# A Strassen layer of one Trainium2 kernel: a quarter matrix is loaded later into a shared buffer, and the gate's columns come in pieces twice as wide

## The chip, the cores and the metric

The kernel runs on one core of a Trainium2 chip. A core has a matrix engine (PE, whose weight loads are shown as PEld), a vector engine (DVE), a scalar engine (ACT), a GpSimd engine (POOL) and a sync engine (SP), which here issues all the DMA transfers of the stage that is changed. Each engine works through its own instructions in the order in which the program gives them; semaphores tie them together. The metric is the device time of one execution in microseconds. Before the change it is 2205.21 us, the median of three runs (2203.11 to 2208.18).

## The reference

One block of a transformer-like encoder, 512 rows of 2048 float32 values, batch 1, one layer:

```python
mod = (silu(c) @ w_ada + b_ada)                     # six vectors of 2048: shift, scale, gate, twice
h = rmsnorm(x, g_pre_mix) * (1 + scale_m) + shift_m
y = token_mixer(h, ...)                             # 8 heads of forgetting attention, 4 heads of gated linear attention
x = x + gate_m * rmsnorm(y, g_post_mix)
h = rmsnorm(x, g_pre_mlp) * (1 + scale_f) + shift_f
y = square(relu(h @ w_mlp_in)) @ w_mlp_out          # 2048 -> 8192 -> 2048
x = x + gate_f * rmsnorm(y, g_post_mlp)
```

The change lies in the product `h @ w_mlp_in` and in the computation of `gate_f`, which is done beside it.

## The kernel before

Every float32 matrix product is done as three products of rounded parts (high by high, low by high, high by low; `split_mm`, lines 972 to 976). ACT makes the high part of an operand, `sw_hi`, by a copy that rounds (L1927), and DVE the low part, `sw_lo`, by a subtraction (L2797).

The first MLP product makes the 8192 hidden values in 16 blocks of 512. The first two blocks are plain. The other 14 are done in 28 sub-units, u = 0 to 27, two per block, each of which takes a 2 x 2 split of the weights and of the activations and does seven products instead of eight (Strassen-Winograd). A unit has the weight quarters A11, A21, A22 and A12, each 128 x 8 x 128 values (512 KB), loaded by `load_quarter` into a raw tile `sw_raw`, and one made from them, SUM. The seven steps stand in this order: P1, P7, P6, P2, P5, P4, P3. Each is 24 matmuls of 256 columns. The operand of a step is one raw tile: A11 (P1), A21 overwritten by S_3 (P7), A11 overwritten by S_2 (P6), A12 (P2), SUM (P5), A22 (P4), A12 overwritten by S_4 (P3). The operand parts have three buffers each, so ACT and DVE may prepare step n when PE has finished step n-3.

What DVE does for unit u stands in its `strassen_in` (lines 2832 to 2874): the seven low parts ("lo P1" and so on below), the four sums `sum_1` to `sum_4` (A21 + A22, A11 - A21, SUM - A11, A12 - A11; lines L2768, L2775, L2781, L2787), and two sums of products in PSUM, `make_u3` (L2804), for which P5 waits, and `make_c22` (L2808), for which P3 waits. `sum_1` and `sum_3` are made for the next unit, at the end of this one. Even units also contain `combine` for the hidden block just finished (four instructions), odd units two low parts of that block (`hidden_lo`, L2716). The finished block goes out in two stores of 1792 KB, `store_hidden` (L687), and ACT waits for both before it writes the next block over it (`relu_pair`, L1869).

Beside all this the kernel accumulates `gate_f` on DVE: `gg += c_act[k] * w_ada[k rows, columns]`, in 64 steps `gf_step` of 512 columns each (L2818), two or three in each of the units 1 to 24, each fed by a transfer of 256 KB through one of two buffers `gf_item`. When 512 columns are complete, ACT and DVE split them (`gf_high`, `gf_low`), PE sums them over the partitions (`gf_rows`, two matmuls) and DVE multiplies by `g_post_mlp` (`gf_columns`): parts 0 to 3 in units 7, 13, 19 and 25.

SP's order in unit u is the loop in lines 868 to 893. After lo P7 it issues A11 and A22 of the next unit, then gate items; when `sum_4` is done A21 and two gate items; in odd units the two stores; after lo P3 it issues A12. A22 can be loaded that early since it has two places in turn: tile 2 in even and tile 5 in odd units (`SW_SLOT`, line 452). Everything SP issues here goes on one DMA queue.

Of the kernel before, what the change touches and what calls it, by code (L numbers as in the profile page):

```python
# [37 lines left out]
ALU = mybir.AluOpType  # L38
# [3 lines left out]
P = 128  # L42
KIB = 1024


def build_block(nc, x, c, w_ada, b_ada, g_pre_mix, g_post_mix, w_in, b_fgate, w_gla_a2, b_gla_a2,
# [71 lines left out]
    with ExitStack() as ctx:  # L118
# [103 lines left out]
        t4_lo = at("t4_lo", [P, XQ, HALF], R_G + 24 * KIB, F32R)  # L222
        SW_RAW_AT = (0, 4, 8, 12, 32, 36)
        sw_raw = [at(f"sw_raw{n}", [P, XQ, P], R_C + KIB * SW_RAW_AT[n]) for n in range(6)]
        SW_OP_AT = (24, 40, 16)
        sw_hi = [at(f"sw_hi{n}", [P, XQ, P], R_C + KIB * SW_OP_AT[n], F32R) for n in range(3)]
        sw_lo = [at(f"sw_lo{n}", [P, XQ, P], R_C + KIB * (SW_OP_AT[n] + 4), F32R) for n in range(3)]
        gf_item = [at(f"gf_item{n}", [P, 512], R_B + (28 + 2 * n) * KIB) for n in range(2)]
        gg = at("gg", [P, D], R_GG)
# [221 lines left out]
        A11, A21, A22, SUM, A12 = range(5)  # L451
        SW_SLOT = ((0, 1, 2, 3, 4), (1, 0, 5, 3, 4))
        SW_OPERAND = (A11, A21, A11, A12, SUM, A22, A12)
# [34 lines left out]
        GF_AT = [[] for _ in range(SUBS)]  # L488
        for g in range(4 * GF_ITEMS):
            GF_AT[1 + 3 * g // 8].append(g)  # L490
        GF_PART = {7: 0, 13: 1, 19: 2, 25: 3}

# [108 lines left out]
        gf_row, GF_ROW_0 = rows_in, 16 * 9  # L601
        sw_in, SW_IN_0 = {0: x_in[0], 1: x_in[1], 2: x_in[2], 4: x_in[3], 5: c_in}, 16
        gf_in, GF_IN_0 = [bfg_in, cum_out], 16
# [30 lines left out]
        def _(sp):  # L634
# [60 lines left out]
            def load_gf(g):  # L695
                part, k = divmod(g, GF_ITEMS)
                if g > 1:
                    sp.wait_ge(gf_used, g - 1)
                src = w_ada_t[:, k:k + 1, GATE_F + 512 * part:GATE_F + 512 * part + 512].rearrange("p o n -> p (o n)")
                sp.dma_start(gf_item[g % 2][:, :], src).then_inc(gf_in[g % 2], 16)  # L700
# [167 lines left out]
            for u in range(SUBS):  # L868
                b, following = block_of(u), u + 1 < SUBS
                stored = u % 2 and b - 1 < FBS - 2  # L870
                sp.wait_ge(sw_lo_done, step_end(u, F_P7))
                if following:
                    load_quarter(u + 1, A11)
                    load_quarter(u + 1, A22)
                else:
                    sp.wait_ge(sw_used, step_end(u, F_P7))
                    load_m2(0, B11)
                    load_m2(0, B22)
                for g in GF_AT[u][2:]:
                    load_gf(g)  # L880
                if following:
                    if u - 1 in GF_PART and GF_PART[u - 1] < 3:
                        load_g_post(GF_PART[u - 1] + 1)
                    sp.wait_ge(sw_sum, SW_SUM_0 + sums_of(u, S_4))
                    load_quarter(u + 1, A21)
                    for g in GF_AT[u + 1][:2]:
                        load_gf(g)
                if stored:
                    store_hidden(b - 1, 0)
                    store_hidden(b - 1, 1)  # L890
                if following:
                    sp.wait_ge(sw_lo_done, step_end(u, F_P3))
                    load_quarter(u + 1, A12)
            sp.wait_ge(sw_used, step_end(SUBS - 1, F_P5))
            load_m2(0, B21)
            sp.wait_ge(sw_lo_done, ALL_STEPS)
            sp.wait_ge(gf_used, 4 * GF_ITEMS)
            load_m2(0, B12)
# [575 lines left out]
        def _(act):  # L1474
# [464 lines left out]
            def gf_high(part):  # L1939
                act.wait_ge(gf_used, GF_ITEMS * (part + 1))  # L1940
                if part:
                    act.wait_ge(gf_sum, GF_SUM_0 + part)
                act.activation(gf_hi[:, :], gg[:, part * 512:part * 512 + 512], ACT.Copy).then_inc(gf_hi_done, 1)
# [104 lines left out]
            def split_operand(i):  # L2048
# [3 lines left out]
                if i >= 4:  # L2052
                    act.wait_ge(v_used, i - 3)
                elif i == 0:
                    act.wait_ge(sw_sum, SW_SUM_0 + 4 * SUBS)
                elif i == 1:
                    act.wait_ge(sw_lo_done, step_end(SUBS - 1, F_P5))
                else:
                    act.wait_ge(sw_used, ALL_STEPS - 3 + i)
# [40 lines left out]
        def _(dve):  # L2100
# [709 lines left out]
            def gf_step(g):  # L2810
                part, k = divmod(g, GF_ITEMS)
                dve.wait_ge(gf_in[g % 2], GF_IN_0 + 16 * (g // 2 + 1))
                if g == 0:
                    dve.wait_ge(gf_row, GF_ROW_0 + 16)
                else:
                    dve.wait_ge(gf_used, g)
                columns = gg[:, 512 * part:512 * part + 512]
                dve.scalar_tensor_tensor(columns, gf_item[g % 2][:, :], c_act[:, k:k + 1], columns, ALU.mult, ALU.add)\  # L2818
                    .then_inc(gf_used, 1)
# [12 lines left out]
            def strassen_in(u):  # L2832
# [19 lines left out]
                if u == 0:  # L2852
                    x_low(3)
                for g in GF_AT[u][1:2]:
                    gf_step(g)
# [4 lines left out]
                split_lo_step(n0 + F_P4)  # L2860
                for g in GF_AT[u][2:]:
                    gf_step(g)
                if u == SUBS - 2:
# [5 lines left out]
                if u + 1 < SUBS:  # L2869
                    sum_1(u + 1)  # L2870
                    sum_3(u + 1)
# [329 lines left out]
```

## Time and profile before

| | |
|---|---|
| median of three runs | 2205.21 us |
| the profiled execution | 2205.21 us |
| its span in the trace | 2203.4 us |
| PE busy | 2126.2 us, 96% |
| DVE busy | 1771.2 us, 80% |
| ACT busy | 967.0 us, 44% |
| mean granted clock of PE | 0.993 |
| the 28 sub-units | 960 to 1570 us of the span, about 610 us |

Busy time of PE is modelled: its matmuls overlap, so a busy share of 96% does not say that it runs at its peak. Engine rows of a timeline give start, duration, engine, line, operation and tiles; where an engine sat idle before an instruction, the row ends with that time and with who ended it. Successive rows of one engine may overlap by about 0.1 us in the trace, so the time an instruction costs in a chain is read from start to start.

### The profile page before, as it was taken

What the parts mean: (1) busy time and instruction counts of PE and PEld (TensorE: products, weight loads), DVE (VectorE), ACT (ScalarE), POOL (GpSimd) and SP (SyncE); (2) the same over time, 40 slices, a digit from 0 to 9 for tenths busy, and PEclk for the clock granted to TensorE, in tenths of its full rate; (3) what the DMA queues carried; (4) which work ended last, traced back from release to release, by engine and by line L of the source; (5) the groups of instructions that cost most, each with busy time, mean ns of one, the idle gap of its engine ahead of it and who ended that gap; (6) DMA issues with size and microseconds to landing.
All of it is one profiled execution on the core that took longest, in us unless ns stands there. A gap on an engine that the chain in (4) does not pass through costs nothing.

```text
span 2203.4 us, 31915 instructions
## 1 busy us (share of the span) xinstructions
PE 2126.2 (96%) x11815; PEld 1823.4 (83%) x11815; DVE 1771.2 (80%) x1963; ACT 967.0 (44%) x1222; POOL 348.3 (16%) x202
## 2 busy tenths in 40 slices
PE   6999999999999999799999999999999999999998
PEld 4688888787777888689999999999888888888886
DVE  7987667677787527688888878887889899898988
ACT  5353343342334225254555455545644434444443
POOL 1000000000000001400000000000035445463644
PEclk9999999999999999999999999999999999999999
DMA  9967647655543444247766676666464765567764
GB/s 362 355 213 241 214 150 243 209 169 157 172 149 122 154 170 153 91 140 229 234 198 197 214 248 194 198 226 208 132 233 156 243 228 180 183 235 240 251 211 171
DMA packets 320735, 444.74 MB, mean 202 GB/s; under 512 B 19854, under 2 KB 184018, under 8 KB 314970
## 3 DMA queue, kind: packets, MB, share of 16 engines
q1 hardware_dynamic: 320354, 442.87, 60.5%
q8 instruction: 87, 1.43, 0.3%
q14 instruction: 46, 0.37, 0.0%
q10 hardware_dynamic: 248, 0.08, 0.0%
HBM read 383.10 MB, written 59.79 MB: 201 GB/s over the span
## 4 chain that ended last, share of the span: by engine, by line
PE 76%; DVE 9%; DMA 6%; issue 4%; ACT 2%; DVEq 1%; POOL 1%; SPq 1%; ACTq 0%; POOLq 0%
PE pair L974 24%; PE pair L976 23%; PE pair L975 23%; DMA sw_raw<-in_w_mlp_in 4%; DVE sw_lo L2797 3%; DMA am_item<-in_w_ada 1%; DMA hid_scratch<-hid_r 1%; PE pair L1197 1%; ACT sw_hi L1927 1%; PE pair L1081 1%; PE pair L1055 1%; DVE sw_raw L2768 1%; DVE gg L2818 1%; DVEq L2706 1%; SPq L757 0%
## 5 line engine op out<-in xcount | busy, mean ns | idle before, releaser
L974 PE MATMUL pair<-in_hi,w_hi 128*128 128x512 f32 (+1 forms) x832 | 341.6, 411 | 12.5 <-DVE w_lo L2113 9.4
L974 PE MATMUL pair<-v_op,hid_r 128*128 128x512 f32 x896 | 349.1, 390 | 2.6 <-issue 1.2
L976 PE MATMUL pair<-v_op,hid_r 128*128 128x512 f32 x896 | 348.6, 389 | 0.0
L975 PE MATMUL pair<-v_op,hid_r 128*128 128x512 f32 x896 | 348.6, 389 | 0.0
L2893 DVE TENSOR_TENSOR v_op<-v_raw,v_op 128x1024 fp32r<-128x1024 f32 x192 | 295.4, 1560 | 57.6 <-ACT v_op L2060 56.5
L2060 ACT ACTIVATE v_op<-v_raw 128x1024 fp32r<-128x1024 f32 x192 | 203.3, 1061 | 276.4 <-PE pair L976 268.0
L976 PE MATMUL pair<-in_hi,w_lo 128*128 128x512 f32 (+1 forms) x832 | 323.2, 389 | 0.0
L975 PE MATMUL pair<-in_lo,w_hi 128*128 128x512 f32 (+1 forms) x832 | 322.1, 387 | 0.0
L2797 DVE TENSOR_TENSOR sw_lo<-sw_raw,sw_hi 128x1024 fp32r<-128x1024 f32 x196 | 238.0, 1219 | 87.5 <-ACT sw_hi L1927 87.2
L1927 ACT ACTIVATE sw_hi<-sw_raw 128x1024 fp32r<-128x1024 f32 x196 | 207.7, 1060 | 213.4 <-PE pair L976 161.6
L3159 POOL TENSOR_TENSOR v_sum<-v_raw,v_raw 128x512 f32<-128x512 f32 x60 | 149.2, 2514 | 950.2 <-DVE v_raw L2908 950.2
L974 PE MATMUL pair<-in_hi,sw_hi 128*128 128x256 f32 x896 | 258.3, 288 | 29.8 <-DVE pair L2808 27.6
L975 PE MATMUL pair<-in_lo,sw_hi 128*128 128x256 f32 x896 | 256.1, 286 | 0.0
L976 PE MATMUL pair<-in_hi,sw_lo 128*128 128x256 f32 x896 | 255.9, 286 | 0.0
L2105 DVE TENSOR_TENSOR w_lo<-w_raw,w_hi 128x1536 fp32r<-128x1536 f32 (+2 forms) x78 | 137.1, 1758 | 87.6 <-ACT w_hi L1479 86.9
L974 PEld LDWEIGHTS pair<-in_hi,sw_hi 128*128 128x128 f32 x896 | 174.4, 195 | 33.8 <-issue 33.3
L974 PEld LDWEIGHTS pair<-v_op,hid_r 128*128 128x128 f32 x896 | 168.2, 188 | 39.5 <-issue 4.1
L976 PEld LDWEIGHTS pair<-v_op,hid_r 128*128 128x128 f32 x896 | 168.2, 188 | 35.0
L975 PEld LDWEIGHTS pair<-v_op,hid_r 128*128 128x128 f32 x896 | 168.2, 188 | 34.7
L974 PEld LDWEIGHTS pair<-in_hi,w_hi 128*128 128x128 f32 x832 | 157.2, 189 | 48.0 <-issue 15.2
L974 PE MATMUL pair<-t_hi,sw_hi 128*128 128x256 f32 x672 | 191.3, 285 | 3.9 <-ACT pair L1931 3.6
L1479 ACT ACTIVATE w_hi<-w_raw 128x1536 fp32r<-128x1536 f32 (+2 forms) x78 | 116.0, 1487 | 176.4 <-PE pair L976 165.3
(324 smaller groups left out, 4176.3 us busy)
## 6 DMA issues: line engine op xcount, KB each, us to landing
v_raw<-in_w_mlp_out SPq DMA_DIRECT2D x128, 512.0 KB, 5.3
sw_raw<-in_w_mlp_in SPq DMA_DIRECT2D x112, 512.0 KB, 5.1
hid_r<-hid_scratch SPq DMA_DIRECT2D x112, 512.0 KB, 6.4
hid_scratch<-hid_r SPq DMA_DIRECT2D x28, 1792.0 KB, 9.8
am_item<-in_w_ada SPq DMA_DIRECT2D x64, 512.0 KB, 8.8
af_item<-in_w_ada SPq DMA_DIRECT2D x64, 512.0 KB, 4.8
w_raw<-in_w_in SPq DMA_DIRECT2D x96, 256.0 KB, 3.5
w_raw<-in_w_in SPq DMA_DIRECT2D x160, 128.0 KB, 3.4
```

The source lines that it names most:

```text
L974: pe.matmul(dst, a[0], b[0], start=start, stop=False, skip_group_check=onto)
L975: pe.matmul(dst, a[0], b[1], start=False, stop=False, skip_group_check=onto)
L976: return pe.matmul(dst, a[1], b[0], start=False, stop=stop, skip_group_check=onto)
L1055: pe.matmul(BA[:, 0:(i + 1) * P], grp[:, q_tile, i * P:i * P + P], grp[:, k_tile, 0:(i + 1) * P], start=True, stop=True).then_inc(fox_qk, 1)
L1081: last = pe.matmul(BB[:, 0:P], prob_t[:, t * P:t * P + P], fv_tok[:, j // TB, t, :], start=(t == 0), stop=(t == i))
L1479: act.activation(view(w_hi[n]), view(w_raw[n]), ACT.Copy).then_inc(hi_done, 1)
L1927: act.activation(sw_hi[n % 3][:, :, :], sw_tile(u, SW_OPERAND[i])[:, :, :], ACT.Copy).then_inc(sw_hi_done, 1)
L2060: act.activation(v_op[i % 4][:, 0, :], raw_of(u, p)[:, h, :], ACT.Copy).then_inc(v_hi, 1)
L2105: dve.tensor_tensor(view(w_lo[n]), view(w_raw[n]), view(w_hi[n]).bitcast(F32), ALU.subtract)\
L2797: dve.tensor_tensor(sw_lo[n % 3][:, :, :], sw_tile(u, SW_OPERAND[i])[:, :, :], sw_hi[n % 3][:, :, :].bitcast(F32), ALU.subtract).then_inc( ...
L2893: dve.tensor_tensor(v_op[i % 4][:, 1, :], raw_of(u, p)[:, h, :], v_op[i % 4][:, 0, :].bitcast(F32), ALU.subtract).then_inc(v_lo, 1)
L3159: last = pool.tensor_tensor(v_sum[:, h, cols], v_raw[q[B22]][:, h, cols], v_raw[q[B11]][:, h, cols], ALU.add)
```

## The change

The second place of A22, tile 5, is given up, and the 4 KB are used to make `gf_item` twice as wide. A22 of the next unit now goes into the tile that holds SUM of this unit (tiles 2 and 3 swap roles from unit to unit). It is free only after lo P5, so its load is issued behind lo P5. `sum_1` of the next unit, which reads it, moves on DVE from behind lo P3 to directly behind lo P4. The two stores of a hidden block are issued apart: the first after lo P7, the second between A21 and A22. The gate is accumulated in 32 steps of 1024 columns, one or two per unit, none of them any longer between lo P4 and lo P3; parts 0 to 3 are finished in units 13, 15, 25 and 26.

```diff
-        SW_RAW_AT = (0, 4, 8, 12, 32, 36)
+        SW_RAW_AT = (0, 4, 8, 12, 32)
...
-        gf_item = [at(f"gf_item{n}", [P, 512], R_B + (28 + 2 * n) * KIB) for n in range(2)]
+        gf_item = [at(f"gf_item{n}", [P, 1024], (R_C + 36 * KIB, R_B + 28 * KIB)[n]) for n in range(2)]
...
-        SW_SLOT = ((0, 1, 2, 3, 4), (1, 0, 5, 3, 4))
+        SW_SLOT = ((0, 1, 2, 3, 4), (1, 0, 3, 2, 4))
...
-        for g in range(4 * GF_ITEMS):
-            GF_AT[1 + 3 * g // 8].append(g)
-        GF_PART = {7: 0, 13: 1, 19: 2, 25: 3}
+        for g in range(2 * GF_ITEMS):
+            GF_AT[1 + 3 * (g // 4) + (0, 1, 1, 2)[g % 4]].append(g)
+        GF_PART = {13: 0, 15: 1, 25: 2, 26: 3}
...
                 sp.wait_ge(sw_lo_done, step_end(u, F_P7))
                 if following:
                     load_quarter(u + 1, A11)
-                    load_quarter(u + 1, A22)
                 else:
...
-                for g in GF_AT[u][2:]:
-                    load_gf(g)
+                if stored:
+                    store_hidden(b - 1, 0)
                 if following:
+                    sp.wait_ge(sw_lo_done, step_end(u, F_P6))
+                    sp.wait_ge(sw_sum, SW_SUM_0 + sums_of(u, S_4))
+                    load_quarter(u + 1, A21)
+                if stored:
+                    store_hidden(b - 1, 1)
+                if following:
+                    sp.wait_ge(sw_lo_done, step_end(u, F_P5))
+                    load_quarter(u + 1, A22)
+                    for g in GF_AT[u + 1]:
+                        load_gf(g)
                     if u - 1 in GF_PART and GF_PART[u - 1] < 3:
                         load_g_post(GF_PART[u - 1] + 1)
-                    sp.wait_ge(sw_sum, SW_SUM_0 + sums_of(u, S_4))
-                    load_quarter(u + 1, A21)
-                    for g in GF_AT[u + 1][:2]:
-                        load_gf(g)
-                if stored:
-                    store_hidden(b - 1, 0)
-                    store_hidden(b - 1, 1)
-                if following:
                     sp.wait_ge(sw_lo_done, step_end(u, F_P3))
                     load_quarter(u + 1, A12)
...
-                for g in GF_AT[u][1:2]:
+                for g in GF_AT[u][1:]:
                     gf_step(g)
                 split_lo_step(n0 + F_P5)
                 make_u3(u)
                 if u in GF_PART:
                     gf_low(GF_PART[u])
                 split_lo_step(n0 + F_P4)
-                for g in GF_AT[u][2:]:
-                    gf_step(g)
+                if u + 1 < SUBS:
+                    sum_1(u + 1)
...
                 split_lo_step(n0 + F_P3)
                 if u + 1 < SUBS:
-                    sum_1(u + 1)
                     sum_3(u + 1)
                 make_c22(u)
```

On SP, in the odd unit u = 3, the order before was this (A11, A22 and A21 of unit 4, two gate items, both stores, A12):

```order
L693 DMA sw_raw0_170<-in_w_mlp_in 128x8x128
L693 DMA sw_raw2_172<-in_w_mlp_in 128x8x128
L693 DMA sw_raw1_171<-in_w_mlp_in 128x8x128
L700 DMA gf_item0_182<-in_w_ada 128x512
L700 DMA gf_item1_183<-in_w_ada 128x512
L687 DMA hid_scratch<-hid_r0_59 128x3584 x2
L693 DMA sw_raw4_174<-in_w_mlp_in 128x8x128
```

and in the changed kernel, same unit, it is this:

```order
L693 DMA sw_raw0_170<-in_w_mlp_in 128x8x128
L687 DMA hid_scratch<-hid_r0_59 128x3584
L693 DMA sw_raw1_171<-in_w_mlp_in 128x8x128
L687 DMA hid_scratch<-hid_r0_59 128x3584
L693 DMA sw_raw2_172<-in_w_mlp_in 128x8x128
L700 DMA gf_item0_181<-in_w_ada 128x1024
L693 DMA sw_raw4_174<-in_w_mlp_in 128x8x128
```

The A22 load (`sw_raw2`) stood ahead of the stores and of A21; it now stands behind them.

On DVE, at the end of the odd unit u = 1, the order before was this (lo P5, u3, lo P4, a gate step, lo P3, `sum_1` and `sum_3` of unit 2, c22, lo P1 of unit 2):

```order
L2797 TENSOR_TENSOR sw_lo2_181<-sw_raw3_173,sw_hi2_178 128x1024
L2804 TENSOR_TENSOR pair1<-pair0,p7_sb_190 128x256
L2797 TENSOR_TENSOR sw_lo0_179<-sw_raw5_175,sw_hi0_176 128x1024
L2818 SCALAR_TENSOR_TENSOR gg_184<-gf_item0_182,c_act_197,gg_184 128x512
L2797 TENSOR_TENSOR sw_lo1_180<-sw_raw4_174,sw_hi1_177 128x1024
L2768 TENSOR_TENSOR sw_raw3_173<-sw_raw1_171,sw_raw2_172 128x1024
L2775 TENSOR_TENSOR sw_raw1_171<-sw_raw0_170,sw_raw1_171 128x1024
L2808 TENSOR_TENSOR pair1<-pair0,p7_sb_190 128x256
L2797 TENSOR_TENSOR sw_lo2_181<-sw_raw0_170,sw_hi2_178 128x1024
```

and in the changed kernel (whose line numbers are one higher here):

```order
L2798 TENSOR_TENSOR sw_lo2_180<-sw_raw2_172,sw_hi2_177 128x1024
L2805 TENSOR_TENSOR pair1<-pair0,p7_sb_189 128x256
L2798 TENSOR_TENSOR sw_lo0_178<-sw_raw3_173,sw_hi0_175 128x1024
L2769 TENSOR_TENSOR sw_raw3_173<-sw_raw1_171,sw_raw2_172 128x1024
L2798 TENSOR_TENSOR sw_lo1_179<-sw_raw4_174,sw_hi1_176 128x1024
L2776 TENSOR_TENSOR sw_raw1_171<-sw_raw0_170,sw_raw1_171 128x1024
L2809 TENSOR_TENSOR pair1<-pair0,p7_sb_189 128x256
L2798 TENSOR_TENSOR sw_lo2_180<-sw_raw0_170,sw_hi2_177 128x1024
```

`sum_1` moved ahead of lo P3, and the first row reads tile 2 as SUM, the tile into which A22 of unit 2 is loaded and which `sum_1` reads three rows further down.

## Rows read from the trace of the kernel before

**Rows 1.** The page: PE and DVE over the whole span.

```profile
PE 2126.2 (96%) x11815; PEld 1823.4 (83%) x11815; DVE 1771.2 (80%) x1963; ACT 967.0 (44%) x1222; POOL 348.3 (16%) x202
```

**Rows 2.** Waits from 940 to 1575 us: total us, times, longest.

```profile
DVE sw_lo L2797 <- ACT sw_hi L1927: 87.2, 48, 6.1
...
ACT hid_f L1869 <- DMA hid_scratch<-hid_r: 36.5, 12, 4.0
PE pair L974 <- DVE pair L2808: 27.6, 14, 2.5
```

**Rows 3.** DVE timeline, an even unit; columns: start, duration, engine, line.

```profile
1353.08 0.42 DVE L2808 TENSOR_TENSOR pair<-pair,p_sb 128x256 f32<-128x256 f32 x1
...
1364.75 1.23 DVE L2797 TENSOR_TENSOR sw_lo<-sw_raw,sw_hi 128x1024 fp32r<-128x1024 f32 x1 [5.42 <-ACT sw_hi L1927]
...
1370.42 0.68 DVE L2702 SCALAR_TENSOR_TENSOR hid_f<-hid_f 128x512 f32<-128x512 f32 x1
...
1373.16 1.22 DVE L2797 TENSOR_TENSOR sw_lo<-sw_raw,sw_hi 128x1024 fp32r<-128x1024 f32 x1
1374.30 1.22 DVE L2768 TENSOR_TENSOR sw_raw<-sw_raw,sw_raw 128x1024 f32<-128x1024 f32 x1
...
1376.76 0.42 DVE L2808 TENSOR_TENSOR pair<-pair,p_sb 128x256 f32<-128x256 f32 x1
```

**Rows 4.** DVE timeline, the odd unit that follows.

```profile
1381.82 2.35 DVE L2797 TENSOR_TENSOR sw_lo<-sw_raw,sw_hi 128x1024 fp32r<-128x1024 f32 x2
...
1387.54 1.23 DVE L2787 TENSOR_TENSOR sw_raw<-sw_raw,sw_raw 128x1024 f32<-128x1024 f32 x1
...
1389.35 1.22 DVE L2797 TENSOR_TENSOR sw_lo<-sw_raw,sw_hi 128x1024 fp32r<-128x1024 f32 x1
...
1396.85 0.42 DVE L2808 TENSOR_TENSOR pair<-pair,p_sb 128x256 f32<-128x256 f32 x1
```

**Rows 5.** ACT timeline, the same odd unit.

```profile
1383.36 0.37 ACT L1931 ACTIVATE pair<-pair 128x256 f32<-128x256 f32 x1 [1.24 <-PE pair L976]
...
1386.60 1.05 ACT L1927 ACTIVATE sw_hi<-sw_raw 128x1024 fp32r<-128x1024 f32 x1
1389.26 1.06 ACT L1927 ACTIVATE sw_hi<-sw_raw 128x1024 fp32r<-128x1024 f32 x1 [1.61 <-PE pair L976]
1392.14 1.06 ACT L1927 ACTIVATE sw_hi<-sw_raw 128x1024 fp32r<-128x1024 f32 x1 [1.82 <-PE pair L976]
```

**Rows 6.** Groups by form from 960 to 1575 us: count, busy, mean ns.

```profile
L2797 DVE TENSOR_TENSOR sw_lo<-sw_raw,sw_hi 128x1024 fp32r<-128x1024 f32 x194 | 235.5, 1219 | 87.5 <-ACT sw_hi L1927 87.2
...
L2818 DVE SCALAR_TENSOR_TENSOR gg<-gf_item,c_act,gg 128x512 f32<-128x512 f32 x64 | 47.7, 745 | 0.0
```

**Rows 7.** The A21 load issued at 1367.26: KB, median us to landing.

```profile
sw_raw<-in_w_mlp_in SPq DMA_DIRECT2D x1, 512.0 KB, 4.1
```

**Rows 8.** SP timeline: the two stores of a block and A12 behind them.

```profile
1393.70 0.91 SPq L687 DMA_DIRECT2D hid_scratch<-hid_r  x2
1394.65 1.12 SPq L693 DMA_DIRECT2D sw_raw<-in_w_mlp_in  x1
```

**Rows 9.** Landings of both stores (1393.6 to 1394.7), then of the later ones alone.

```profile
hid_scratch<-hid_r SPq DMA_DIRECT2D x2, 1792.0 KB, 9.3
...
hid_scratch<-hid_r SPq DMA_DIRECT2D x1, 1792.0 KB, 11.6
sw_raw<-in_w_mlp_in SPq DMA_DIRECT2D x1, 512.0 KB, 12.6
```

**Rows 10.** All 112 loads of quarters (L693).

```profile
DMA to landing us min/median/max: 3.9/5.1/13.4
```

**Rows 11.** PE timeline: the longest of its waits for c22.

```profile
1025.98 0.36 PE L974 MATMUL pair<-in_hi,sw_hi 128*128 128x256 f32 x1 [2.48 <-DVE pair L2808]
```

**Rows 12.** Stretches, PE alone: length, busy (matmuls), granted clock, DMA share, GB/s.

```profile
1026.00:1032.00 6.00, 6.00 (x38) 0.72 0.05 16
1034.00:1040.00 6.00, 6.00 (x52) 1.00 0.68 191
```

More of the change, by code:

```diff
@@ L222, in build_block @@
         t4_lo = at("t4_lo", [P, XQ, HALF], R_G + 24 * KIB, F32R)
-        SW_RAW_AT = (0, 4, 8, 12, 32, 36)
-        sw_raw = [at(f"sw_raw{n}", [P, XQ, P], R_C + KIB * SW_RAW_AT[n]) for n in range(6)]
+        SW_RAW_AT = (0, 4, 8, 12, 32)
+        sw_raw = [at(f"sw_raw{n}", [P, XQ, P], R_C + KIB * SW_RAW_AT[n]) for n in range(5)]
         SW_OP_AT = (24, 40, 16)
@@ L601, in build_block @@
         gf_row, GF_ROW_0 = rows_in, 16 * 9
-        sw_in, SW_IN_0 = {0: x_in[0], 1: x_in[1], 2: x_in[2], 4: x_in[3], 5: c_in}, 16
+        sw_in, SW_IN_0 = x_in + [c_in], 16
         gf_in, GF_IN_0 = [bfg_in, cum_out], 16
@@ L695, in load_gf @@
             def load_gf(g):
-                part, k = divmod(g, GF_ITEMS)
+                half, k = divmod(g, GF_ITEMS)
                 if g > 1:
                     sp.wait_ge(gf_used, g - 1)
-                src = w_ada_t[:, k:k + 1, GATE_F + 512 * part:GATE_F + 512 * part + 512].rearrange("p o n -> p (o n)")
+                src = w_ada_t[:, k:k + 1, GATE_F + 1024 * half:GATE_F + 1024 * half + 1024].rearrange("p o n -> p (o n)")
                 sp.dma_start(gf_item[g % 2][:, :], src).then_inc(gf_in[g % 2], 16)
@@ L896, in _ @@
             sp.wait_ge(sw_lo_done, ALL_STEPS)
-            sp.wait_ge(gf_used, 4 * GF_ITEMS)
+            sp.wait_ge(gf_used, 2 * GF_ITEMS)
             load_m2(0, B12)
@@ L1939, in gf_high @@
             def gf_high(part):
-                act.wait_ge(gf_used, GF_ITEMS * (part + 1))
+                act.wait_ge(gf_used, GF_ITEMS * (part // 2 + 1))
                 if part:
@@ L2056, in split_operand @@
                 elif i == 1:
-                    act.wait_ge(sw_lo_done, step_end(SUBS - 1, F_P5))
+                    act.wait_ge(sw_lo_done, ALL_STEPS - 1)
                 else:
@@ L2810, in gf_step @@
             def gf_step(g):
-                part, k = divmod(g, GF_ITEMS)
+                half, k = divmod(g, GF_ITEMS)
                 dve.wait_ge(gf_in[g % 2], GF_IN_0 + 16 * (g // 2 + 1))
@@ L2816, in gf_step @@
                     dve.wait_ge(gf_used, g)
-                columns = gg[:, 512 * part:512 * part + 512]
-                dve.scalar_tensor_tensor(columns, gf_item[g % 2][:, :], c_act[:, k:k + 1], columns, ALU.mult, ALU.add)\
+                part = gg[:, 1024 * half:1024 * half + 1024]
+                dve.scalar_tensor_tensor(part, gf_item[g % 2][:, :], c_act[:, k:k + 1], part, ALU.mult, ALU.add)\
                     .then_inc(gf_used, 1)
```

## The prediction

> **What bounds the kernel now.** The first view is the page's busy line [rows 1]: PE is busy for 96% of the span. That says where the work is, but its matmuls overlap in the records, so the reader should next look at who waits for whom in the stretch of the 28 sub-units [rows 2]. There PE stands still for 27.6 us, in 14 waits of up to 2.5 us, for `make_c22` on DVE; ACT waits 36.5 us, in 12 waits, for the stores of the hidden blocks; and DVE waits 87.2 us for ACT. So PE sets most of the pace, DVE a little of it, and DVE has some slack: 6.2 us per pair of units.
>
> The third view is the DVE timeline from one c22 to the next, since P3 of a unit can't begin before its c22, and so the c22 times are the beat of the stage. An odd unit takes 1396.85 - 1376.76 = 20.1 us [rows 3, 4]. PE's own seven steps need about as much: high parts that wait for a step of PE come 1392.14 - 1389.26 = 2.88 us apart [rows 5], and 7 x 2.88 = 20.2 us. An even unit takes 1376.76 - 1353.08 = 23.7 us [rows 3]. In it DVE sits idle for 5.4 us ahead of lo P2, which waits for ACT, which had been waiting for the stores; and then DVE goes without a pause through sum 4, lo P5, u3, lo P4, `combine`, lo P3, two sums and c22, while PE runs out of work. A pair is 43.8 us.
>
> **The load that comes late.** Until now A22 of the next unit was loaded a whole unit ahead. Now it is issued when lo P5 is done, and `sum_1`, which needs it, is the second low part behind that: only u3 and lo P4 stand between. DVE takes its work in order, so behind the waiting `sum_1` stand `combine` (even units), lo P3, sum 3, c22 and all of the next unit; PE waits for c22, and SP with A12 for lo P3. The work in between is short: u3 and lo P4 are 1.6 us (duration of one low part 1.22 [rows 6], plus 0.4 for u3, which has the form of c22 [rows 3]). No load of a quarter in the trace landed in less than 3.9 us [rows 10]. The wait is there in every one of the 27 units with a follower. Its size differs by unit.
>
> *Even units, 14 of them.* Take the previous c22 as zero. In the trace P7's result is copied and the high part for P5 begins at 1386.60 - 1376.76 = 9.8 [rows 3, 5]; this hangs on PE's steps alone, and it ends at 10.9. Low P5 can then begin at 10.9, or at about 11.6 in the third of the units that have a gate step just before; it ends at 12.1 or 12.8, 12.3 in the mean. This takes it that ACT no longer waits for the stores: they will be issued earlier (below). Now A22 is issued with only A21 near it, some 2 us older; such a load landed after 4.1 us [rows 7], and I take 4.3: 16.6. From there the rest is what DVE did before in another order: `combine`, lo P3, sum 1, sum 3 took 1376.76 - 1370.42 = 6.3 us [rows 3]. c22 comes at 22.9 instead of 23.7: 0.8 us gained here, and about 1 in the two units of three that have no gate step before lo P5: 14 us in all. PE, whose P3 began 0.6 after c22, ends P4 at 20.8 and still waits some 2.7 us.
>
> *Odd units with stores, 13 of them.* In the trace DVE begins lo P5 at 1389.35 - 1376.76 = 12.6 after c22 with no idle row on the way [rows 3, 4]. The program has two gate steps of 0.745 there [rows 6]; there will be 1.33 of the wide ones in the mean. A wide step is not in the trace. It costs no more than two of 745 ns, and hardly less than the other DVE operations of 1024 columns, 1219 ns [rows 6]; I take 1.25. That adds 0.2, and lo P5 ends at 14.0. The load of A22 stands in SP's order behind the second store. The trace has this very thing, with A12 in A22's place: stores issued at 1393.7 and 1394.2, A12 at 1394.65; they landed after 7.0 (twice the mean 9.3 less 11.6), 11.6 and 12.6 us [rows 8, 9]. So in a full queue each store takes 5.1 us and a quarter 1.5 us behind what is ahead of it. In the changed kernel the first store is issued behind lo P7 and A11, at 1381.82 + 2.35 / 2 - 1376.76 = 6.3; it ends near 6.3 + 1.4 + 7.0 = 14.7 or a little later. A21 is issued behind sum 4, at 12.1 (1387.54 + 1.23 + 0.1 - 1376.76 [rows 3, 4]), the second store at 12.6, A22 at 14.0. They come out of the queue at about 16.3, 21.4 and 22.9, or 0.7 later if the older transfers of the previous unit are still there. I take 23.5, which is 9.5 us behind lo P5. `sum_1` starts, and the rest without `combine` is 6.3 - (1373.16 - 1370.42) = 3.6 [rows 3]: c22 at 27.1 instead of 20.1. That is 7.0 us lost in each, 91 us in all. The bounds: with the shortest landing, 3.9, c22 is at 21.5 (+1.4 each, 18 us); with the longest, 13.4 [rows 10], at 31.0 (+10.9, 142 us).
>
> **What the wait does to PE's clock.** PE now stands still for 27.1 + 0.6 - 20.8 = 7 us once per pair. After a wait of 2.48 us [rows 11] the granted clock fell from 2.4 to 1.2 GHz for a part of the next 6 us (mean 0.72), and PE did 38 matmuls in it against 52 in an equal stretch at full clock [rows 12]: 14 matmuls of 0.12 us, 1.7 us. That happened behind few of the 14 waits, since the mean clock of the span is still 0.993. Behind a standstill nearly three times as long I take it to happen every time. It falls into the even unit, where lo P5 hangs on PE's P7, so most of it counts: 1.5 us x 13 = 20 us, with bounds of 0 and of twice that, 40 us.
>
> **What is cheap.** The gate: 32 x 1.25 = 40 us of DVE work instead of 64 x 0.745 = 47.7 [rows 6]. The 8 us saved lie in stretches that are now followed by a wait for A22 or by PE's pace; what of them counts is in the sums above. Gate items are loaded behind A22, a unit before their use: free. The later parts 2 and 3 of the gate move two matmuls and three small operations to unit 26: below 2 us, taken as nothing. Stores: the first goes out about 7 us earlier against the clock of the unit (6.3 instead of 1393.70 - 1376.76 = 16.9 less what the gate items cost SP), both have landed before c22 of the odd unit, and the 36.5 us that ACT waited [rows 2] go away; that is the gain counted in the even units. A21, A11 and A12 come as early as before or are used much later; the last A22 of unit 27 feeds no sum. The seam behind unit 27 waits for lo P4 instead of lo P5 for one operand, and other work of ACT stands before it: nothing.
>
> **The sum.** 2205.2 us (the profiled execution, equal to the median of the runs; 1.8 us of it lie outside the span) + 91 - 14 + 20 = 2302; I forecast 2300 us, 4.3% slower.
>
> **Rivals.**
>
> *A: the small load does not wait for the large store.* Then A22 lands in odd units as in even ones, 4.3 after lo P5: c22 at 14.0 + 4.3 + 3.6 = 21.9, +1.8 x 13 = 23, less 14: about 2214 us, with little of the clock's part. Against it stands that A12 took 12.6 us behind the stores [rows 9], though that alone can't tell a queue kept in order from a shared bandwidth. The Trainium skill, in "DMA: Bandwidth & Descriptors", section "Queues, rings and completion order", speaks for this rival: descriptors are consumed in ring order, but a later one may finish its write before an earlier one, and completion is not first in, first out per issuing engine. By that rule alone the time would be this rival's; the row of A12 speaks for the other.
>
> *B: faster.* One mechanism: A22 lands under u3 and lo P4, and what is left is the gain of the stores and of the shorter gate. Its place is `sum_1`; then odd units fall to PE's 20.2 and even ones to about 21 (lo P4 behind PE's P6, then 6.3), 2.6 us per pair, some 35 us: 2170. With a landing of L in both kinds, a pair is (12.3 + L + 6.3) + (14.0 + L + 3.6) = 36.2 + 2L; that is the 43.8 of now at L = 3.8 us, and below it the kernel is faster. No quarter has landed that fast [rows 10], so this has little chance, and at the shortest landing, 3.9, in every unit the time would be that of before within 0.2%.
>
> *C: worse than the sum.* Landings nearer 13.4, and two falls of the clock per pair: 2205 + 142 - 14 + 30 = 2360. For it: the queue in odd units is fuller than in the example, with A11, both stores, A21 and wide gate items. Against it: these are spread over 15 us.
>
> **How the numbers follow.** The forecast's case has 0.74, with its own range of 2265 to 2340; A 0.12, B 0.05, C 0.09. A range of 2245 to 2345 leaves A and B, and most of C out, a little under 2 in 10 with what lies between. What can be told from no change is 0.2%, about 4.4 us. Faster has 0.05 (B); within it 0.03, the low edge of A with landings near 3.9; slower 0.92, the rest of A with the forecast and C.
>
> **What will show it.** In the changed trace DVE's `sum_1` should have a wait of its own for the DMA of `sw_raw`, about 8 us in odd and 2.5 us in even units, some 130 to 140 us in all; the landing of A22 should be near 9.5 us in odd and 4.3 in even units; c22 to c22 about 27 and 23 (24 to 25 with the clock); PE's waits for c22 should rise from 27.6 to about 130 us, the granted clock should fall below full speed once per pair, and ACT's wait for the stores should be gone. The prediction is wrong if A22 lands within 5 us in odd units, or if `sum_1` doesn't wait.

## The result and the profile after

The changed kernel takes 2344.4 us (median; 2339.2 to 2344.6), the kernel before 2205.9 us in the same comparison. The ratio is 1.062, 95% interval 1.060 to 1.064: 6.2% slower, 138.6 us. The forecast was 2300 us with a range of 2245 to 2345, so the direction and the mechanism held, and the loss was 1.46 times the 95 us forecast. The time lies 0.6 us inside the upper edge of the range; that it fell inside and not just outside is luck. The profiled execution has a span of 2343.0 us.

The page of the changed kernel, to be put beside [rows 1]; the line with PEclk is the granted clock of PE in 40 slices of the span:

```profile
PE 2174.4 (93%) x11815; PEld 1873.3 (80%) x11815; DVE 1772.4 (76%) x1931; ACT 968.8 (41%) x1222; POOL 348.4 (15%) x202
...
PEclk9999999999999999988888889888899999999999
```

DVE's busy time is that of before, 1772 us against 1771, although 32 gate steps of 1.278 us stand in the place of 64 of 0.745 (40.9 against 47.7 us); PE did the same 11815 matmuls, and its busy time rose by 48 us. Work that takes longer with the same instructions points at the clock, and the second line shows it: 11 slices have an 8, all in the stage of the 28 sub-units, where the kernel before had a 9 throughout. Of the waits from 940 to 1720 us these answer to [rows 2]:

```profile
DVE sw_raw L2769 <- DMA sw_raw<-in_w_mlp_in: 147.5, 27, 9.2
...
PE pair L975 <- DVE pair L2809: 126.0, 27, 6.9
```

L2769 is `sum_1`. It had no wait for a transfer before; it now has one in each of the 27 units, 147.5 us in all. PE's wait for c22 went from 27.6 to 126.0 us. The wait of ACT for the stores is gone from the list. The DVE timeline shows how that comes about in one odd and one even unit (to be put beside [rows 3, 4]; c22 is L2809, lo L2798, sum 1 L2769):

```profile
1311.22 0.43 DVE L2809 TENSOR_TENSOR pair<-pair,p_sb 128x256 f32<-128x256 f32 x1
...
1324.77 1.23 DVE L2798 TENSOR_TENSOR sw_lo<-sw_raw,sw_hi 128x1024 fp32r<-128x1024 f32 x1 [0.40 <-ACT sw_hi L1928]
...
1336.41 1.22 DVE L2769 TENSOR_TENSOR sw_raw<-sw_raw,sw_raw 128x1024 f32<-128x1024 f32 x1 [7.75 <-DMA sw_raw<-in_w_mlp_in]
...
1339.82 0.43 DVE L2809 TENSOR_TENSOR pair<-pair,p_sb 128x256 f32<-128x256 f32 x1
...
1353.53 1.22 DVE L2798 TENSOR_TENSOR sw_lo<-sw_raw,sw_hi 128x1024 fp32r<-128x1024 f32 x1
...
1359.90 1.23 DVE L2769 TENSOR_TENSOR sw_raw<-sw_raw,sw_raw 128x1024 f32<-128x1024 f32 x1 [3.19 <-DMA sw_raw<-in_w_mlp_in]
...
1366.06 0.43 DVE L2809 TENSOR_TENSOR pair<-pair,p_sb 128x256 f32<-128x256 f32 x1
```

In the odd unit lo P5 ends at 1326.0 and `sum_1` starts 10.4 us later; in the even unit, 1354.75 and 5.15 us. Two rows on transfers, of SP's issues at 1326.0 (the odd unit's A22, behind a store issued 1.2 us ahead of it) and at 1354.8 (the even unit's), say why; the last column is us to landing:

```profile
sw_raw<-in_w_mlp_in SPq DMA_DIRECT2D x1, 512.0 KB, 10.3
...
sw_raw<-in_w_mlp_in SPq DMA_DIRECT2D x1, 512.0 KB, 5.0
```

These are two loads. Over the 13 odd and 13 even units 1 to 26 the means are 10.1 and 5.7 us, and the longest landing in an odd unit is 11.7 us.

And this is PE behind those stalls: one matmul that ends the wait for c22 of the odd unit and one for that of the even unit, then two stretches of 6 us, behind the stall and ten us later (length, busy and matmuls, granted clock, DMA share, GB/s), to be put beside [rows 11, 12]:

```profile
1340.39 0.55 PE L975 MATMUL pair<-in_hi,sw_hi 128*128 128x256 f32 x1 [5.07 <-DVE pair L2809]
...
1366.63 0.55 PE L975 MATMUL pair<-in_hi,sw_hi 128*128 128x256 f32 x1 [3.70 <-DVE pair L2809]
...
1340.00:1346.00 6.00, 5.61 (x29) 0.56 0.30 86
1350.00:1356.00 6.00, 6.00 (x52) 1.00 0.32 91
```

29 matmuls against 52 in the same time: a mean of 0.56 is 1.2 GHz for most of it. The first matmul behind 26 of the 27 stalls takes 0.55 us instead of the 0.36 of [rows 11], so the clock has fallen before the work comes back, behind the short stalls too.

The beat of the stage, from the start of one c22 to the next, is the measure for all that follows. It is the mean over the 13 odd and 13 even units 1 to 26, read from the DVE timeline of each kernel. The beats are those of the profiled execution and the time is the median of all, which mostly agree; the profiled execution of e2 took 2267.1 us, 6 more than its median:

| kernel | odd unit, us | even unit, us | pair, us | time, us |
|---|---|---|---|---|
| before | 20.5 | 23.4 | 43.9 | 2206 |
| changed | 28.2 | 26.15 | 54.4 | 2344.4 |
| A22 one unit ahead (e1) | 23.3 | 22.0 | 45.3 | 2221.0 |
| second store behind A22 (e2) | 23.8 | 24.7 | 48.5 | 2260.7 |
| stores on ACT's queue (e3) | 27.1 | 26.0 | 53.05 | 2329.0 |
| idle matmuls too late (e4) | 28.6 | 30.7 | 59.25 | 2404.7 |
| idle matmuls in the stall (e5) | 28.15 | 24.0 | 52.15 | 2316.7 |
| before, A22 late (e6) | 21.9 | 23.5 | 45.5 | 2226.9 |
| e1 with sum 1 behind lo P3 (e7) | 22.3 | 21.4 | 43.7 | 2203.1 |
| before, stores ahead of gate items (e8) | 20.2 | 23.7 | 43.85 | 2205.5 |
| e7 with the first store ahead (e9) | 20.7 | 21.3 | 42.0 | 2178.4 |
| before, first store ahead (e10) | 20.2 | 21.75 | 41.9 | 2178.2 |
| e2 with idle matmuls (e11) | 23.65 | 24.05 | 47.7 | 2258.9 |

13 pairs of 10.5 us more are 136 us; the ends of the stage give the rest. The same timelines split a beat into the way from c22 to the end of lo P5, the wait until `sum_1` starts, and the way from there to the next c22 (means, us):

| kernel | odd: to lo P5, wait, rest | even: to lo P5, wait, rest |
|---|---|---|
| forecast | 14.0, 9.5, 3.6 | 12.3, 4.3, 6.3 |
| changed | 14.6, 10.2, 3.4 | 14.2, 5.8, 6.2 |
| e5 | 13.95, 10.8, 3.4 | 12.4, 5.4, 6.2 |

### The profile page after: what moved, and what is told of

The parts are those of the page before. It is cut to its first block, busy times and chain, and to the rows that moved or that the text cites. A ratio compares the mean times of both kernels' runs of the same rounds, so it can differ in the third digit from the quotient of the medians.

```text
span 2343.0 us, 31846 instructions
## 1 busy us (share of the span) xinstructions
PE 2174.4 (93%) x11815; PEld 1873.3 (80%) x11815; DVE 1772.4 (76%) x1931; ACT 968.8 (41%) x1222; POOL 348.4 (15%) x202
## 4 chain that ended last, share of the span: by engine, by line
PE 73%; DMA 9%; DVE 9%; issue 4%; ACT 2%; POOL 1%; DVEq 1%; SPq 0%; POOLq 0%; ACTq 0%
PE pair L975 23%; PE pair L977 22%; PE pair L976 22%; DMA sw_raw<-in_w_mlp_in 9%; DVE sw_lo L2798 3%; DVE sw_raw L2776 1%; ACT sw_hi L1928 1%; PE pair L1198 1%; DVE sw_raw L2769 1%; PE pair L1082 1%; PE pair L1056 1%; DVEq L2707 1%; DVE hid_f L2708 0%; DVE pair L2809 0%; PE pair L1073 0%
## 5 line engine op out<-in xcount | busy, mean ns | idle before, releaser
L975 PE MATMUL pair<-in_hi,sw_hi 128*128 128x256 f32 x896 | 283.8, 317 | 126.2 <-DVE pair L2809 126.0
L975 PEld LDWEIGHTS pair<-in_hi,sw_hi 128*128 128x128 f32 x896 | 199.4, 223 | 131.1 <-issue 130.7
L2798 DVE TENSOR_TENSOR sw_lo<-sw_raw,sw_hi 128x1024 fp32r<-128x1024 f32 x196 | 239.2, 1221 | 78.2 <-ACT sw_hi L1928 77.1
L976 PE MATMUL pair<-in_lo,sw_hi 128*128 128x256 f32 x896 | 279.0, 311 | 0.0
L977 PE MATMUL pair<-in_hi,sw_lo 128*128 128x256 f32 x896 | 277.6, 310 | 0.0
L976 PEld LDWEIGHTS pair<-in_lo,sw_hi 128*128 128x128 f32 x896 | 199.6, 223 | 0.0
L977 PEld LDWEIGHTS pair<-in_hi,sw_lo 128*128 128x128 f32 x896 | 198.3, 221 | 0.0
```

Source lines behind the costliest of these rows:

```text
L975: pe.matmul(dst, a[0], b[0], start=start, stop=False, skip_group_check=onto)
L976: pe.matmul(dst, a[0], b[1], start=False, stop=False, skip_group_check=onto)
L977: return pe.matmul(dst, a[1], b[0], start=False, stop=stop, skip_group_check=onto)
L2798: dve.tensor_tensor(sw_lo[n % 3][:, :, :], sw_tile(u, SW_OPERAND[i])[:, :, :], sw_hi[n % 3][:, :, :].bitcast(F32), ALU.subtract).then_inc( ...
```

## The experiments

**e1: A22 one unit ahead.** The changed kernel, with A22's second place and early load back. The two edits that matter, beside a single buffer for the wide gate items, which the space now forces:

```diff
-        SW_SLOT = ((0, 1, 2, 3, 4), (1, 0, 3, 2, 4))
+        SW_SLOT = ((0, 1, 2, 3, 4), (1, 0, 5, 3, 4))
...
                 sp.wait_ge(sw_lo_done, step_end(u, F_P7))
+                for g in GF_AT[u][1:]:
+                    load_gf(g)
                 if following:
                     load_quarter(u + 1, A11)
+                    load_quarter(u + 1, A22)
```

> The changed kernel with A22 given its second place back and loaded behind lo P7, one unit ahead; the wide gate steps stay, with a single buffer for their item; sum 1 stays behind lo P4, the stores stay early. If the late A22 is the whole cause, the wait of sum 1 for the DMA (147.5 us) is below 15 us, PE's waits for c22 fall from 126 to below 20 us, a pair of units takes 41 to 42 us instead of 54.3, and the time is 2165 to 2190 us, below the kernel before its change (2206), by the stores that no longer hold ACT. Rival: part of the loss comes from the new order of DVE or the wide gate steps; then it stays above 2206.

Measured: 2221.0 us, 123 us faster than the changed kernel (ratio to before 1.006, 1.005 to 1.008). So nine tenths of the loss hang on the late A22, but not all: the time stays above that of before, and the expectation of 2165 to 2190 us failed. The waits of this kernel name what is left:

```profile
DVE sw_raw L2771 <- DMA sw_raw<-in_w_mlp_in: 56.9, 19, 5.0
...
PE pair L977 <- DVE pair L2811: 40.7, 27, 3.8
```

`sum_1` still waits for a transfer. It is A21, the other operand: behind each of the 19 waits `sum_1` starts within 0.1 us of the landing of A21, and at least 1.5 us behind that of A22. A21 is issued behind sum 4 and, in odd units, behind the first store, and takes 7.3 us there in the mean, against 4.4 in the kernel before.

**e2: the second store behind A22.**

```diff
-                if stored:
-                    store_hidden(b - 1, 1)
                 if following:
                     sp.wait_ge(sw_lo_done, step_end(u, F_P5))
                     load_quarter(u + 1, A22)
+                if stored:
+                    store_hidden(b - 1, 1)
```

> The changed kernel with the second store of a block issued behind A22 instead of ahead of it, nothing else. If the queue is worked in order, A22 lands in odd units after 4.3 to 5.5 us instead of 10.3, c22 there comes 5 us sooner, and with a shorter stall in the odd units some of the clock comes back: 13 x 5.1 = 66 us less to 97 us less, 2247 to 2278 us. If A22 waits for something else than the store ahead of it (bandwidth of the late A21, DVE's order), less than 20 us is gained: above 2324 us.

Measured: 2260.7 us, 84 us faster than the changed kernel, inside the span given. A22 in odd units landed after 5.9 us in the mean instead of 10.1, somewhat later than the 4.3 to 5.5 expected, and odd units got 4.4 us shorter; with the shorter stall before them the even units got 1.4 us shorter too. One line in SP's order carries 60% of the loss.

**e3: the stores on another queue.** SP's two stores of the odd units go; ACT issues them on its own DMA queue:

```diff
+            def store_hidden(b, part):
+                rows = slice(7 * part, 7 * part + 7)
+                act.wait_ge((h_hi, h_lo)[part], 2 * b + 2)
+                act.dma_start(hid_dram[b, :, rows, :], hid_r[0][:, rows, :].bitcast(F32)).then_inc(hid_out, 16)
...
+                    if stored and i == F_P6:
+                        store_hidden(b - 1, 0)
+                    if stored and i == F_P5:
+                        store_hidden(b - 1, 1)
```

> The changed kernel with both stores of the odd units issued by ACT on its own DMA queue, the second right behind the high part for P5, so at about the time at which SP issued it. Same bytes at the same time, only another queue. Theory of one queue in order: A22 has only A21 ahead of it on its queue and shares the engines with the store, so it lands after 5 to 7 us instead of 10.3, 40 to 70 us are gained: 2275 to 2305 us. Rival, shared bandwidth served in the order of issue whatever the queue: A22 still lands after about 10 us, 2335 to 2350 us.

Measured: 2329.0 us, 15 us faster. That lies in neither of the two spans given; the one for shared bandwidth (2335 to 2350) is the nearer one, and that for the queue in order fell. In the odd unit near 1313 us of this kernel the second store was issued at 1313.7, A22 at about 1316.2, on different queues. They landed after

```profile
hid_scratch<-hid_r ACTq DMA_DIRECT2D x1, 1792.0 KB, 7.8
...
sw_raw<-in_w_mlp_in SPq DMA_DIRECT2D x1, 512.0 KB, 9.3
```

So the store was done at 1321.5 and A22 at 1325.5. On a queue of its own A22 needs 9.3 us instead of 10.3 (means over the 13 odd units: 9.0 and 10.1), and even that is mostly its later issue: from the issue of the second store to the landing of A22 it is 11.8 us here and 11.5 in the changed kernel. A21, issued 1 us behind the store, now waits for it as well (8.1 us, against 4.6 when it went ahead). What the DMA engines did from 1315.7 to 1319.9 us shows why; q10 is ACT's queue and q1 SP's (packets, MB, time taken as a share of 16 engines):

```profile
q10 hardware_dynamic: 112, 1.61, 103.6%
q1 hardware_dynamic: 19, 0.01, 0.8%
```

A21 and A22 were both in SP's queue for most of these 4.2 us, and the engines spent them on the store. What delays A22 is thus the store issued ahead of it, on whichever queue it stands; issued behind A22 (e2) it does not. The prediction had the number nearly right (9.5), by a sum for one queue worked in order; the rival "the small load does not wait for the large store" fell with both. The Trainium skill, in "DMA: Bandwidth & Descriptors", section "Queues, rings and completion order", says that the queues of SP and ACT are rings on the same 16 DMA engines, and that each engine takes its rings in turn, a whole packet at a time, which is typically some 9 to 17 descriptors. The first half agrees with the rows above. As to the second, the page of e3 counts 3992 packets on ACT's queue and that of the changed kernel 248: 144 for each of the 26 stores, or 9 for each engine. If each of these is one descriptor, an engine's whole share of a store may be a single turn by that rule of the Trainium skill. This is an estimate from its figure of 9 to 17; it would agree with the rows above, but no run here has stores of another size to test it.

**e4: idle matmuls ahead of the wait for c22.**

```diff
+                    if i == F_P3 and u < SUBS - 2:
+                        pe.wait_ge(h_relu, relus_to(b - 1))
+                        for _ in range(48 if m else 24):
+                            pe.matmul(bank[4 * (1 - b % 2) + C_X][:, 0:HALF], in_hi[:, XQ, 0:P], in_hi[:, XQ + 1, 0:HALF],
+                                      start=True, stop=True)
                     if i == F_P3:
                         pe.wait_ge(c22_ready, u + 1)
```

> The changed kernel with idle matmuls (24 in even, 48 in odd units, into a PSUM bank that nobody reads) ahead of PE's wait for c22, in units 0 to 25: 2.9 and 5.8 us of the 3.6 and 5.4 us that PE stands still there. They do no useful work. If half clock behind the stalls costs 3 us per pair (2.1 in even units, 0.8 in odd), the mean granted clock goes from 0.96 to 0.98 or more, a pair takes 51 to 52 us instead of 54.3, and the time is 2300 to 2315 us. Rival: the clock costs only the 1.5 us per pair of the prediction or less, since DVE hides it, and the rest of the overshoot is the DMA: 2325 to 2345 us.

Measured: 2404.7 us, slower still. A fault of the experiment, and one line of the timeline shows it:

```profile
1337.64 4.54 PE L1406 MATMUL pair<-in_hi 128*128 128x256 f32 x24 [3.58 <-issue]
```

PE was idle for 3.6 us first and did the 24 matmuls afterwards: at the head of each step PE waits for the high and low part of its operand, and lo P3 is itself queued behind `sum_1`. The matmuls stood behind that wait. It tests nothing about the clock.

**e5: the same matmuls directly behind P4.**

```diff
                     last.then_inc(sw_used, 1)
+                    if i == F_P4 and u < SUBS - 2:
+                        pe.wait_ge(h_relu, relus_to(b - 1))
+                        for _ in range(48 if m else 24):
+                            pe.matmul(...)
```

> The changed kernel with the same idle matmuls, 24 in even and 48 in odd units, but directly behind the last matmul of P4. In the run before they stood behind PE's waits for the high and low part of P3, which come late themselves, so they ran after the stall and only added 2.9 and 5.8 us. Here they run in the stall. If half clock behind the stalls costs 3 us per pair of units (2.1 even, 0.8 odd), the mean clock rises from 0.96 to 0.98 or more, a pair takes 51 to 52 us instead of 54.3, and the time is 2300 to 2315 us. Rival: DVE and the transfers set the pace so far that the clock costs 1.5 us per pair or less: 2325 to 2345 us.

Measured: 2316.7 us, 27.7 us faster than the changed kernel, though PE does 13 x 24 + 13 x 48 = 936 matmuls more. It is 1.7 us above the expected span, and nearer to it than to the rival's. The granted clock is back. This is the stretch from 960 to 1680 us in the changed kernel (length; busy us and instructions of PE, PEld, DVE, ACT and POOL; clock, DMA share, GB/s):

```profile
960.00:1680.00 720.00, 597.38 (x4469) 592.03 (x4468) 494.19 (x462) 309.91 (x331) 0.00 (x0) 0.88 0.50 169
```

and the same stretch in this one:

```profile
960.00:1680.00 720.00, 686.47 (x5589) 679.06 (x5588) 512.55 (x484) 324.41 (x347) 0.00 (x0) 0.99 0.51 173
```

By the table the even unit got 2.15 us shorter and the odd one not at all (0.06). The split of the beat shows where the clock costs. In even units lo P5, which hangs on PE's P7, ends 1.8 us sooner, and all of it counts. In odd units it ends 0.7 us sooner, but the wait for A22 gets 0.6 us longer: the load comes out behind the store in either case, and that hides the clock.

**e6: before, with the load of A22 late.**

```diff
                     load_quarter(u + 1, A11)
-                    load_quarter(u + 1, A22)
...
                     load_quarter(u + 1, A21)
+                    sp.wait_ge(sw_lo_done, step_end(u, F_P5))
+                    load_quarter(u + 1, A22)
                     for g in GF_AT[u + 1][:2]:
```

> The kernel before, with only the load of A22 moved behind lo P5 (right behind A21, ahead of the gate items and of both stores), its two places and DVE's order kept. Sum 1 stands behind lo P3 there. A22 should land some 4.5 us behind lo P5; u3, lo P4, combine and lo P3 cover 5.5 us in even units and u3, lo P4 and lo P3 2.8 to 3.5 us in odd ones. So if a late A22 costs only what DVE's order and the store ahead of it leave uncovered, the time is 2206 to 2230 us. Rival: the late load by itself costs most of the 138 us: above 2260 us.

Measured: 2226.9 us, ratio 1.009 (1.007 to 1.011), inside the span expected. The late load alone costs 19 us, not 138. `sum_1` stands behind lo P3 here, and A22 ahead of the stores; it waits 14.8 us in all:

```profile
DVE sw_raw L2769 <- DMA sw_raw<-in_w_mlp_in: 14.8, 12, 2.0
```

The other 119 us need what the change did beside it; e7 (below) and e2 point at `sum_1` ahead of lo P3 and `combine`, and at the store ahead of A22. No run adds these two one by one to the late load.

**e7: e1 with sum 1 back behind lo P3.**

```diff
                 split_lo_step(n0 + F_P4)
-                if u + 1 < SUBS:
-                    sum_1(u + 1)
...
                 split_lo_step(n0 + F_P3)
                 if u + 1 < SUBS:
+                    sum_1(u + 1)
                     sum_3(u + 1)
```

> The changed kernel with A22 in its second place and loaded one unit ahead (as in the first run of this set, 2221 us), and sum 1 put back behind lo P3. That first run still waited 56.9 us in sum 1 for a transfer; I read it as A21, which is issued behind sum 4 and behind the first store. If so, this wait falls below 15 us, and the time is 2175 to 2195 us, faster than the kernel before. Rival: the waiting only moves, or the wide gate steps with one buffer cost as much: 2206 us or more.

Measured: 2203.1 us, ratio 0.998 (0.997 to 0.999), 18 us less than e1. The wait of `sum_1` fell from 56.9 to 20.2 us, not below 15, and the gain missed the expected 2175 to 2195. Even units are 2.0 us shorter than in the kernel before, as stores no longer hold ACT; odd ones are 1.8 us longer, since A21 stands behind the first store.

**e8: before, with the stores ahead of the gate items.**

```diff
                     load_quarter(u + 1, A21)
-                    for g in GF_AT[u + 1][:2]:
-                        load_gf(g)
                 if stored:
                     store_hidden(b - 1, 0)
                     store_hidden(b - 1, 1)
                 if following:
+                    for g in GF_AT[u + 1][:2]:
+                        load_gf(g)
                     sp.wait_ge(sw_lo_done, step_end(u, F_P3))
```

> The kernel before, with both stores of a block issued right behind A21, ahead of the gate items whose buffers SP waits for. This takes the part of the change that was reckoned as its gain, alone: the stores come about 5 us sooner, ACT no longer waits 36.5 us for them, and even units get 1.5 to 2.5 us shorter: 2170 to 2190 us. Rival: DVE is at its own limit in even units, and the wait just moves: 2195 to 2206 us.

Measured: 2205.5 us, ratio 1.000 (0.999 to 1.001): no gain, where 16 to 36 us were expected. The waits say where the gain went:

```profile
DVE gg L2818 <- DMA gf_item<-in_w_ada: 41.1, 12, 4.2
...
ACT sw_hi L1927 <- DMA sw_raw<-in_w_mlp_in: 20.9, 13, 2.6
...
ACT hid_f L1869 <- DMA hid_scratch<-hid_r: 7.9, 11, 1.3
```

ACT waits 7.9 us for the stores instead of 36.5 [rows 2], but DVE now waits for gate items (41.1 us; none before) and ACT 20.9 us for A12. The same bytes have to pass between sum 4 and P2 of the next unit, whichever goes first.

**e9 and e10: the first store ahead of A11 and A22.** The first store needs only ACT's high parts, which are ready some 3 us behind c22, while A11 and A22 go at 6.3 us; behind c22 the DMA engines have little to do (a share of 0.05 in the first row of [rows 12]). Taken out of the rush behind sum 4:

```diff
+                if stored:
+                    store_hidden(b - 1, 0)
                 sp.wait_ge(sw_lo_done, step_end(u, F_P7))
```

with the second store right behind A21. e9 is e7 with this, e10 the kernel before with it.

> The kernel of the run with sum 1 put back (A22 one unit ahead, wide gate steps with one buffer, sum 1 behind lo P3; 2203 us, odd units 22.3 and even ones 21.4 us), with one thing moved: the first store of a block is issued ahead of A11 and A22, as soon as ACT has written its rows, instead of behind them. If the odd units lose their 2 us because A21 is queued behind this store, odd units come back to 20.2 to 20.6 us, even ones stay at 21.4, and the time is 2175 to 2190 us, faster than the kernel before. Rival: the transfers of the odd unit (two stores, four quarters, the gate) are too many whatever their order; then odd units stay near 22 us and the time within 5 us of 2203.

> The kernel before, with the first store issued ahead of A11 and A22 and the second right behind A21; narrow gate steps, DVE's order as before. Stores moved ahead of the gate items alone gave nothing (2205.5 us): DVE then waited 41 us for gate items and ACT 21 us for A12. With the first store out of that rush, these waits fall below 20 us together and ACT's wait for stores below 5 us; even units go from 23.4 to about 22, odd ones stay at 20.2 to 20.5: 2185 to 2195 us. Rival: no gain, 2203 to 2209 us, since DVE's own work in even units sets their length.

Measured: 2178.4 us, ratio 0.987 (0.986 to 0.989), and 2178.2 us, ratio 0.988 (0.986 to 0.989). Both beat both kernels, by 28 us the one before and by 166 us the changed one; e10 came out 7 us better than expected. Neither has a wait of ACT for a store among its waits any longer. e9, with the wide gate steps, and e10, with the narrow ones, can't be told apart: the 7 us of DVE time that the wide steps save buy nothing that can be seen.

**e11: e2 with 16 idle matmuls behind P4 in units 0 to 25.** The place is that of e5:

```diff
+                    if i == F_P4 and u < SUBS - 2:
+                        pe.wait_ge(h_relu, relus_to(b - 1))
+                        for _ in range(16):
+                            pe.matmul(...)
```

> The changed kernel with the second store behind A22 (2260.7 us alone) and 16 idle matmuls behind P4 in units 0 to 25, 1.9 us each (in the changed kernel 24 and 48 of them gave 28 us back). If the clock's share goes with the length of the stall, less is left to win here: the stalls are 2.8 us in the mean and the clock mean 0.979. 8 to 20 us less: 2240 to 2253 us, clock 0.99 or more. Rival: the clock's part was the same for every stall, 28 us again: 2233 us; or none: 2258 to 2263 us.

Measured: 2258.9 us, not to be told from the 2260.7 of e2; the 8 to 20 us expected did not come. The clock of the stretch from 960 to 1600 us went from 0.94 to 0.99 in the two profiles, PE's wait for c22 from 75.5 to 32.8 us, and a pair from 48.5 to 47.7 us. The idle matmuls, 26 x 16 x 0.12 = 50 us, are more than the 43 us of waiting they replaced, so some probably ran into useful time; that is argued, not shown. Since the profiled execution of e2 was 6 us slower than its median, the 0.8 us between the two pairs is no evidence of a gain. What the clock costs in e2 is thus not isolated, and stays open.

## Why the prediction was right, and where it was short

*The late A22 makes `sum_1` wait in every unit, and all of DVE and PE's P3 behind it.* Right. 27 waits; 147.5 us against the 130 to 140 expected; 9/10 of the loss goes with it (e1).

*Odd units: 27.1 us.* 28.2 measured, and 28.15 with the clock restored (e5), so this term was short by 1.1 us in itself. In the changed kernel `sum_1` started 10.2 us behind lo P5 instead of 9.5, lo P5 ended at 14.6 instead of 14.0, and the rest was 0.2 shorter; in e5 lo P5 came as worked out and the landing had all of the excess (10.8). And the mean odd unit of the kernel before was 20.5, not 20.1. 13 x (28.2 - 20.5) = 100 us instead of 91. That A22 waits for the store ahead of it was right; that this is a matter of one queue in order was not, as on another queue the load is nearly as slow (e3).

*Even units: 22.9 us, a gain of 14 us.* This is the step that failed in sign. With the clock restored even units took 24.0 (e5), against 23.4 in the kernel before: a loss of 0.6 each, 8 us, instead of a gain of 1, 14 us. The term that was mis-sized is the landing of A22, taken as 4.3 us from one row of an A21 load: `sum_1` started 5.4 us behind lo P5 in e5 (5.8 in the changed kernel), while the other two terms were right (12.4 and 6.2 us against 12.3 and 6.3). A22 is issued there while A21 is still on its way. The one even unit read, 23.7, was also 0.3 longer than their mean. And the sum itself was off: 22.9 is already the mean with and without a gate step, so the gain by it is 14 x 0.8 = 11 us and not 14. The gain itself is real, but only where A22 isn't late: 1.6 to 2.1 us per even unit in e7, e9 and e10.

*The clock: 1.5 us per pair, 20 us.* The mechanism was right, its size and its place were not. It was taken to follow only the long stall of the odd units, put at 7 us (5.5 measured in the mean). It follows the 3 to 4 us stalls of the even ones as well. What it costs in odd units is hidden, and in even ones, which follow the long stall, it is 2.15 us. 13 x 2.15 = 28 us, and e5 gave 27.7 us back. Of the 44 us by which the forecast was short this is 8, the even units 22, the odd ones 9; of the other 5 the rounding of 2302 to 2300 is 2, and the rest stands in the first and last unit of the stage (c22 of unit 0 comes 3.2 us later, the last beat is 20.5 instead of 18.1).

*The gate is nearly free.* Right: a wide step takes 1.278 us (1.25 taken), and e9 and e10 differ by nothing.

*Rivals.* A fell with the 10.3 us of A22, and B with the shortest stall of `sum_1`, 2.4 us. C had two conditions. Its landings near 13.4 us did not come (11.7 at the longest), but its two falls of the clock per pair did, and its 2360 us lie nearer to the 2344 measured than the forecast's 2300. The second fall cost next to nothing, though, since the odd units hide it, so C is no better an account of the time. The terms of the sum that missed all missed to one side; that each was worked out with the transfers as they are in a quiet unit fits this, but only the landings show it.

## What to carry to other kernels

A load that is moved behind the release of a shared buffer must be counted against the first instruction that reads it, and that instruction against everything queued behind it: here the late load alone cost 19 us, with its reader pulled forward and a store put ahead of it 138 us. Before large stores are moved, add up the bytes that must pass between two fixed points of a unit; moving one store to where the DMA engines were idle gave 28 us (e10), while putting both stores ahead of the gate items within the rush gave nothing (e8). Where PE waits several us in each round, add what it loses in clock afterwards, and count it only where something waits for PE.

## What the runs showed of the hardware

That a stall of only 3 to 4 us costs PE its clock each time was not expected. In the kernel before the clock fell behind 4 of the 14 waits for c22, all four of 2.3 to 2.5 us; the wait of [rows 11] is one of them, and behind two others of 2.5 us (at 1157.86 and 1421.59) it did not fall. Behind the 27 stalls of 3 to 7 us of the changed kernel it fell every time, so that the stage ran at a mean of 0.88. Filling the stalls with idle matmuls brought it to 0.99 and the whole kernel 28 us forward. And a 512 KB load that is issued 1.2 us behind a 1792 KB store takes 10.3 us, 9.3 us if the store is on ACT's queue (2.5 us ahead there), 6.7 us if the second store is issued behind it (e2, the same unit), and 4.1 us with no other transfer just ahead of it [rows 7]. With the store on ACT's queue (e3) the engines all but finished it before they took up the two loads of SP's queue: 112 packets of the one against 19 of the other in 4.2 us.
